# Low part of the fourth and eighth down-projection piece of each expert made by GpSimd

**Profile.** The page is one execution under the profiler, slowest core; times in us unless marked ns, Lnnn a source line. Parts: engine busy times, 40 slices in busy tenths (PEclk is TensorE's granted clock), DMA queues, the critical chain, the costliest instruction groups (busy, mean ns, idle before and its releaser), DMA issues.

```text
span 1385.6 us, 16783 instructions
## 1 busy us (share of the span) xinstructions
PE 1290.2 (93%) x6068; PEld 1051.4 (76%) x6068; DVE 967.6 (70%) x1113; ACT 745.1 (54%) x848; POOL 17.5 (1%) x16
## 2 busy tenths in 40 slices
PE   4988989999979896899999999999999999999994
PEld 4947877888858765788788788788788788788783
DVE  2434566445444535687888887987988978978985
ACT  2423434334311422677676776676767767767671
POOL 0000000000000300000000000000000000000000
PEclk8995599999989897899999999999999999999998
DMA  8370032555551322577987887797797798789770
GB/s 295 123 273 0 1 119 94 230 230 232 235 222 75 122 66 87 198 310 299 406 331 299 370 368 301 330 406 296 312 426 299 311 400 327 310 362 363 314 293 32
DMA packets 45887, 348.82 MB, mean 252 GB/s; under 512 B 5168, under 2 KB 12688, under 8 KB 20496
## 3 DMA queue, kind: packets, MB, share of 16 engines
q1 hardware_dynamic: 40688, 335.29, 60.2%
q10 hardware_dynamic: 5152, 12.91, 2.6%
HBM read 347.11 MB, written 1.07 MB: 251 GB/s over the span
## 4 chain that ended last, share of the span: by engine, by line
PE 83%; DVE 9%; ACT 4%; issue 3%; DMA 1%; DVEq 0%; ACTq 0%; SPq 0%
PE ps L1435 22%; PE ps L1437 21%; PE ps L1436 21%; PE ps L1416 5%; DVE gu_lo L924 3%; PE ps L1529 2%; PE ps L1790 2%; PE ps L1503 2%; ACT moe_up_hi L597 2%; PE ps L1515 1%; PE ps L1772 1%; DVE W L1344 1%; PE ps L1541 1%; DMA W<-in_l_w_in 1%; ACT W L638 1%
## 5 line engine op out<-in xcount | busy, mean ns | idle before, releaser
L924 DVE TENSOR_TENSOR gu_lo<-gu,moe_up_hi 128x2048 fp32r<-128x2048 f32 x176 | 402.4, 2287 | 70.9 <-ACT moe_up_hi L597 70.0
L597 ACT CAST moe_up_hi<-gu 128x2048 fp32r<-128x2048 f32 x176 | 336.6, 1914 | 0.0
L1435 PE MATMUL ps<-moe_up_hi,xg_hi 128*128 128x512 f32 x704 | 279.5, 397 | 13.1 <-DVE gu_lo L924 10.8
L1437 PE MATMUL ps<-moe_up_hi,xg_lo 128*128 128x512 f32 x704 | 275.4, 391 | 0.0
L1436 PE MATMUL ps<-gu_lo,xg_hi 128*128 128x512 f32 x704 | 275.2, 391 | 0.0
L924 DVE TENSOR_TENSOR dn_lo<-dn,moe_dn_hi 128x2048 fp32r<-128x2048 f32 x88 | 201.1, 2285 | 12.1 <-ACT moe_dn_hi L597 12.1
L597 ACT CAST hT_hi<-ps 128x256 fp32r<-128x256 f32 x110 | 41.0, 373 | 288.5 <-PE ps L1772 199.2
L597 ACT CAST moe_dn_hi<-dn 128x2048 fp32r<-128x2048 f32 x88 | 168.6, 1916 | 20.7 <-PE ps L1437 20.2
L1436 PE MATMUL ps<-dn_lo,hT_hi 128*128 128x512 f32 x440 | 171.8, 390 | 0.0
L1435 PEld LDWEIGHTS ps<-moe_up_hi,xg_hi 128*128 128x128 f32 x704 | 132.7, 188 | 51.1 <-DVE gu_lo L924 21.8
L1437 PEld LDWEIGHTS ps<-moe_up_hi,xg_lo 128*128 128x128 f32 x704 | 132.7, 189 | 28.6
(11 more groups left out here) (232 smaller groups left out, 1690.8 us busy)
## 6 DMA issues: line engine op xcount, KB each, us to landing
gu<-in_l_exp_gate_up SPq DMA_DIRECT2D x88, 2048.0 KB, 12.0
dn<-in_l_exp_down SPq DMA_DIRECT2D x88, 1024.0 KB, 11.9
gu<-in_l_ffn_gate_up SPq DMA_DIRECT2D x11, 2048.0 KB, 9.3
dn<-in_l_ffn_down SPq DMA_DIRECT2D x11, 1024.0 KB, 4.8
W<-in_l_w_out ACTq DMA_DIRECT2D x2, 4096.0 KB, 17.8
W<-in_l_w_in SPq DMA_DIRECT2D x4, 1608.0 KB, 12.7
W<-in_l_w_in SPq DMA_DIRECT2D x1, 2656.0 KB, 19.4
W<-in_l_w_in SPq DMA_DIRECT2D x1, 2560.0 KB, 13.5
```

The lines of the kernel that those rows point to most:

```text
L597: return nc.scalar.copy(dst, src)
L924: return v.tensor_tensor(dst, src, hi.bitcast(F32), ALU.subtract)
L1435: mm(dst, a_hi, b_hi, start=start, stop=False)
L1437: return mm(dst, a_lo, b_hi, start=False, stop=stop)
```

**Timings so far.**

| | us |
|---|---|
| median of 3 | 1388.18 (1386.31 to 1388.25) |
| span of the profiled execution | 1385.6 |
| TensorE matmul busy | 1290.2 (93%) |
| VectorE busy | 967.6 (70%) |
| ScalarE busy | 745.1 (54%) |
| GpSimd busy | 17.5 (1%) |

**Task.**

```python
def swiglu(x, w_gate, w_up, w_down):
    return (jax.nn.silu(x @ w_gate) * (x @ w_up)) @ w_down

def moe_swiglu(x, router, w_gate, w_up, w_down):      # D = 1024, D_FF = 2816, 8 experts, top 2
    xt = x.reshape(-1, x.shape[-1])
    logits = (xt @ router).astype(f32)
    top_v, top_i = lax.top_k(logits, TOP_K)
    gates = jax.nn.softmax(top_v, axis=-1)
    combine = jnp.sum(jax.nn.one_hot(top_i, N_EXPERTS, dtype=f32) * gates[..., None], axis=1)
    y = jnp.zeros_like(xt)
    for e in range(N_EXPERTS):
        y = y + combine[:, e:e + 1].astype(xt.dtype) * swiglu(xt, w_gate[e], w_up[e], w_down[e])
    return y.reshape(x.shape)
```

**Modification.** GpSimd runs the subtraction for pieces q = 3 and q = 7 of each expert's down weights, in a loop over the experts of its own. It waits for the same high part as VectorE did, and signals with a semaphore of its own, for which TensorE waits ahead of the down products of these pieces. VectorE skips them; so that the counts of `lo_made` stay as they were, its next subtraction (first gate/up half of q+2) adds 2.

```diff
+POOL_DN = (3, 7)
...
+        pool_lo_made = sem("pool_lo_made")
...
+            def moe_pass(first):
+                with pool.Fori(first, first + NE) as e:
+                    for q in POOL_DN:
+                        pool.wait_ge(hi_made, moe_dn_part(e, q, False))
+                        hi = dn_hi[1][:, q % 2 * DN:(q % 2 + 1) * DN]
+                        nc.gpsimd.tensor_tensor(dn_lo[DN_SLOT[q]][:, :], dn[DN_SLOT[q]][:, :], hi.bitcast(F32),
+                                                ALU.subtract).then_inc(pool_lo_made, 1)
+
+            moe_pass(0)
+            pool.wait_ge(route_done, 1)
+            over = pool.value_load(overflow[0:1, 0:1], min_val=0, max_val=S)
+            with pool.If(over > CAP):
+                moe_pass(NE)
...
-            def lo_up(slot, hi, h, count):
+            def lo_up(slot, hi, h, count, parts=1):
                 dve.wait_ge(hi_made, count)
                 cols = slice(h * DN, (h + 1) * DN)
-                low(gu_lo[slot][:, cols], gu[slot][:, cols], hi[:, :]).then_inc(lo_made, 1)
+                low(gu_lo[slot][:, cols], gu[slot][:, cols], hi[:, :]).then_inc(lo_made, parts)
...
             def moe_lo_up(e, q, h):
-                lo_up(UP_SLOT[q % NC], moe_up_hi[HI_BUF[2 * (q % NC) + h]], h, moe_up_part(e, q, h))
+
+                parts = 2 if h == 0 and q - 2 in POOL_DN else 1
+                lo_up(UP_SLOT[q % NC], moe_up_hi[HI_BUF[2 * (q % NC) + h]], h, moe_up_part(e, q, h), parts)
...
-                    if up or q == NC:
+                    if (up or q == NC) and q - 1 not in POOL_DN:
                         moe_lo_dn(e, q - 1, last)
...
-                pe.wait_ge(lo_made, moe_dn_part(e, q, last))
+                if q in POOL_DN:
+                    pe.wait_ge(pool_lo_made, len(POOL_DN) * e + POOL_DN.index(q) + 1)
+                else:
+                    pe.wait_ge(lo_made, moe_dn_part(e, q, last))
```

**After the run.** About level: a run takes 0.41% more time than it did.

The changed kernel takes 1392.08 us, median of 15 runs, against 1387.19 us for the kernel before, median of 15. The ratio is 1.0041, with a 95% interval of 1.0023 to 1.0058: it is slower, by 3 to 8 us. Some executions of every kernel, 4 of these 15 before and 1 of these 15 after, finish about 8 us early, which moves the medians apart; without them the medians are 1388.25 and 1392.08 us, 3.8 us apart. The profiled execution has a span of 1389.5 us where the one of before had 1385.6 us.

What follows compares the result with a forecast made beforehand. TensorE was taken to bound the expert stretch. From 1388.2 us, plus 3.6 us for mutual exclusion of VectorE and GpSimd, minus 0 for relief, came 1391.8 us, range 1386.8 to 1397 us; without exclusion 1388.2 us.

Steps and rivals of the forecast that it cites:

- Taking the work off VectorE gains about nothing: In the expert stretch, work taken off VectorE mostly lengthens its idle time waiting for ScalarE, so the gain is near 0.
- The strongest way to a faster kernel: VectorE's lighter lead removes most of the 10.8 us waits at each expert's third chunk: 1378 us; chance of faster 0.10.
- GpSimd's pass takes 4.7 us: One moved subtraction on GpSimd takes twice 2.36 us, 4.7 us; its result, needed a chunk later, makes no wait itself.
- 0.45 us per expert at the fourth piece, 3.6 us in all: If the engines exclude each other (6 in 10), VectorE's gate/up subtraction ends 0.45 us late; eight experts give 3.6 us.
- Nothing at the eighth piece: Beside the next expert's gather, TensorE has over 4 us of other work, so the eighth piece adds nothing.

**Why the prediction was right, and where its sum was off.**

**The main cause.** VectorE's subtraction with two SBUF inputs and GpSimd's do not run at the same time; whichever comes second is held until the other's instruction ends. Each of the 16 GpSimd subtractions, 4.62 us long, began 1.8 us before VectorE's next gate/up subtraction was due, which held that one for 2.8 us: its record went from 2.29 to 4.94 us. Once per expert, at the fourth down piece, this made TensorE, which sets the pace, start a chunk late, and an expert took 101.16 instead of 100.83 us; in the last expert the eighth piece cost another 0.79 us. With the GpSimd instruction cut into four, VectorE got in between two of them, its longest record was 3.42 us, and an expert took 100.93 us. With seven pieces instead of two on GpSimd, the kernel took 1418.65 us against 1386.81 us.

The Trainium skill, page SBUF — State Buffer, section "Who interferes with whom", says that a VectorE instruction with two SBUF inputs contends with a GpSimd one that reads SBUF, over a shared pair of ports that is an exclusive lock, and that the order of issue decides which one blocks. The traces agree: VectorE's subtraction ended 2.15 us after GpSimd's (1004.01 and 1006.16 us, and with quarters 1004.63 and 1006.78 us), a GpSimd quarter that came second ended 1.2 us after VectorE's, and a subtraction with only one SBUF input kept its 0.41 us beside a running GpSimd instruction.

**"Taking the work off VectorE gains about nothing": right.** VectorE idles 1.3 us for ScalarE before a gate/up subtraction in the same chunk, so lighter work mostly lengthens such waits: with 36.6 us of work left out, they grew by 27.6 us. The kernel with the two low parts left out altogether took 1386.84 us against 1386.81 us of before, with TensorE's waits at 10.8 us in nine, as before. By the trace of it the relief is at most 0.17 us per expert, 1.4 us in all.

**The strongest way to a faster kernel, "the lead of VectorE, lighter by 4.6 us per expert, reaches TensorE's wait of 1.3 us in each expert": it did not.** That wait was 1.30 us before and with GpSimd doing the work, and 1.32 us with the work left out. The reason was named: it comes from VectorE catching up after the scatter of the expert before, at a point that both pieces lie too far from. Only the place was miscounted. The prediction puts it at each expert's third chunk; by the kernel's order (after the scatter VectorE makes the low parts of down piece q = 1 and then of gate/up piece q = 3) it is the fourth, in all experts but the first.

**"GpSimd's pass takes 4.7 us": right**, it took 4.62 us. The Trainium skill, page GPSIMD Engine Reference, section "Elementwise — side-by-side cycle accounting", has 4497 ns for a `tensor_tensor` add of 2048 fp32 numbers, against 2293 ns on VectorE; the trace here has 4616 and 2285 ns for its subtraction. The result itself was in time: no wait of TensorE on GpSimd occurred with two pieces.

**"0.45 us per expert at the fourth piece, 3.6 us in all": right in kind, a little high.** If the two engines exclude each other, VectorE's held subtraction was to end 0.45 us after TensorE wants it. At the transpose behind the late chunk TensorE was 0.43 us behind the kernel before; by the same place in the next expert 0.33 us were left, 2.6 us in eight experts. How the 0.10 us came back was not tried; the kernel with the low parts left out gained a like amount, 0.17 us per expert.

**"Nothing at the eighth piece": right for seven experts, wrong for the last.** The reason given was that the gather of the next expert's tokens leaves TensorE over 4 us of other work. It leaves 3.5 us (1029.36 to 1032.88 us in the kernel before), which was enough: VectorE's subtraction was held just as long (4.93 us, to 1040.54 us) and TensorE began the chunk at 1043.65 us, without a wait. The last expert has no next one to gather for, which the prediction passed over, and there the eighth piece cost 0.79 us. The two errors nearly cancel: 2.6 + 0.8 = 3.4 us against the 3.6 us forecast.

**That 1392.08 us came so near to the forecast 1391.8 us is partly luck.** Besides the two errors that cancel, the medians of 15 runs are 4.9 us apart, not 3.6, from a start of 1387.19 and not 1388.2 us. The two profiled spans are 3.9 us apart, 3.4 us of it in the experts and about 0.5 us ahead of them, where nothing was changed.

**What to carry to other kernels.**

Before a low-load engine is given work of a loaded one, ask two things of the timeline: whether the loaded engine idles anyway right behind the work (then taking the work off only lengthens the idle time), and what it will want to run while the other works. Between VectorE and GpSimd, twice the duration on GpSimd can cost VectorE more than it saved: here 2.65 us held for 2.29 us saved. If such an overlap is wanted, place it beside a stretch in which TensorE has work of its own, and cut GpSimd's instruction small, since the hold lasts for one instruction: with quarters an expert lost 0.10 us and not 0.33. Cutting does not make much work on GpSimd free, though. With seven pieces in quarters the kernel still took 1400.27 us against 1386.81 us.

**What the runs showed of the hardware that was not expected.**

A held instruction is recorded from the moment it is ready, so the hold shows as a longer instruction and not as idle time: VectorE's busy time rose by 7.7 us although it had 36.6 us less to do. The same holds for GpSimd, whose quarters of 1.30 us were recorded with up to 3.37 us. And the hold is not confined to two-input subtractions: with seven pieces on GpSimd, two `tensor_scalar` instructions on 128x128 numbers beside a GpSimd subtraction took 4.57 us together instead of 0.60 us.
